# Expert stages: a seventh weight slot in the residual rows, loads in another order, the third gather ahead of the scatters

### What is the reference?

```python
h = h + y                                    # mixer output
h = h + hierarchical_moe(rmsnorm(h, norm_ffn[layer]), ...)
# inside, per expert e of group g (reference computes all tokens, gated):
a = xt @ w1[g][e]; b = xt @ w3[g][e]         # [528, 1024] @ [1024, 256]
hid = silu(a) * b * gate[e]                  # gate is zero but for a token's two experts
out += hid @ w2[g][e]                        # [.., 256] @ [256, 1024]
```

### What does the change do?

- The ring has seven slots. The seventh has no space of its own: its w1 and w3 lie in `h[:, 0:4]`, its w2 in `xn[:, 0:2]`.
- `h[:, 0:4]` is stored to DRAM (`residual_rows`) tile by tile beside the normed rows, and loaded back behind the stage's last weight loads. The combine's VectorE waits for that.
- The seventh slot's w1 and w3 are loaded right after the routing's fill, its w2 once the scatters from `xn` are done.
- In the loop SyncE issues w1 and w3 of expert e, then w2 of expert e-1, so that it waits for slots in the order in which they come free.
- There are two gather buffers, both of their own. The third gather waits only for the first pair to be turned, and stands ahead of the scatters of tiles 3 to 0.
- Extra turns take slots other than the seventh.

```diff
-RING, EARLY = 6, 4
-PAIRS, XBUF = NE // 2, 3
+RING, EARLY = 7, 4
+PAIRS, XBUF = NE // 2, 2
+EXTRA_TURNS = [n for n in range(NE, NE + 2 * AROUND) if n % RING < RING - 1][:AROUND]
...
+                if t < NT - 1:
+                    sp.dma_start(kept[P * t:P * t + P, :], h[:, t, :]).then_inc(s_kept, 16)
...
+            def place_in_rows(self, xn):
+
+                self.w1.append(h[:, 0:2, :].rearrange("p a (c f) -> p (a c) f", f=HID))
+                self.w3.append(h[:, 2:4, :].rearrange("p a (c f) -> p (a c) f", f=HID))
+                self.w2.append(xn[:, 0:2, :])
...
-                fresh = al(f"m{L}_x_fresh", [P, XBUF - 1, D])
-                xg = [*(fresh[:, b, :] for b in range(XBUF - 1)), xn[:, 0, :]]
+                fresh = al(f"m{L}_x_fresh", [P, XBUF, D])
+                xg = [fresh[:, b, :] for b in range(XBUF)]
...
+                def scatter_extras(pool, t, done):
+                    r = rows_of(t)
+                    for k in range(2):
+                        pool.indirect_dma_start(xs[:, :], bass.IndirectOffsetOnAxis(posx[0:r, k, t:t + 1], 0), xn[0:r, t, :], None,
+                                                bounds_check=SLOTS - 1, oob_is_err=False).then_inc(done, 16)
...
                         route_gpsimd(pool)
-                        for p in range(1, XBUF - 1):
+                        for p in range(1, XBUF):
                             gather(pool, p, xg, s_x)
...
-                        for t in reversed(range(tiles)):
-                            for k in range(2):
-                                r = rows_of(t)
-                                pool.indirect_dma_start(xs[:, :], bass.IndirectOffsetOnAxis(posx[0:r, k, t:t + 1], 0), xn[0:r, t, :], None,
-                                                        bounds_check=SLOTS - 1, oob_is_err=False).then_inc(s_sm if t == NT - 1 else s_sc, 16)
+                        if tiles == NT:
+                            scatter_extras(pool, NT - 1, s_sm)
                         pool.wait_ge(s_rows, 1)
-                        pool.wait_ge(s_sc, scattered)
-                        gather(pool, XBUF - 1, xg, s_x)
                         for e in range(NE):
                             p = e // 2 + XBUF
                             if e % 2 == 0 and p < PAIRS:
                                 pool.wait_ge(s_tx, p - XBUF + 1)
                                 gather(pool, p, xg, s_x)
+                            if e == 0:
+                                for t in reversed(range(NT - 1)):
+                                    scatter_extras(pool, t, s_sc)
...
                         route_sync(sp)
+                        sp.wait_ge(s_kept, 16 * (NT - 1) * (L + 1))
+                        ring.load_w13(sp, RING - 1, RING - 1)
...
-                        for e in range(RING, NE):
-                            load_tile(e, e % RING, e - RING)
-
-                        sp.wait_ge(s_sc, scattered)
+                        for e in range(RING, NE + 1):
+                            if e < NE:
+                                sp.wait_ge(s_ab, e - RING + 1)
+                                ring.load_w13(sp, e, e % RING)
+                            if e > RING:
+                                sp.wait_ge(s_y, e - RING)
+                            else:
+                                sp.wait_ge(s_sc, scattered)
+                            ring.load_w2(sp, e - 1, (e - 1) % RING)
+
...
+                        sp.wait_ge(s_ab, NE // RING * RING)
+                        for t in range(NT - 1):
+                            sp.dma_start(h[:, t, :], kept[P * t:P * t + P, :]).then_inc(s_back, 16)
...
+                        dve.wait_ge(s_back, 16 * (NT - 1) * (L + 1))
```

More of the change, by code:

```diff
@@ L152, in build @@
         ys = nc.dram_tensor("ys_rows", [SLOTS, D], F32).ap()
+        kept = nc.dram_tensor("residual_rows", [T, D], F32).ap()
         s_in, s_one, s_clear = [sem(f"input{t}_loaded") for t in range(NT)], sem("ones_set"), sem("slots_cleared")
@@ L164, in build @@
         s_xt, s_scaled = sem("rows_stored"), sem("router_scaled")
+        s_kept, s_back = sem("residual_kept"), sem("residual_back")
         gcol = sb("gain_columns", [P, KC])
@@ L441, in moe_phase @@
         def moe_phase(L, ring, scope, tiles, bank):
-            ring.place(scope, RING - EARLY)
+            ring.place(scope, RING - 1 - EARLY)
+            ring.place_in_rows(xn)
             with ExitStack() as inner:
@@ L446, in moe_phase @@
                 xgT = al(f"m{L}_xgT", [P, 2, KC, P])
-                fresh = al(f"m{L}_x_fresh", [P, XBUF - 1, D])
-                xg = [*(fresh[:, b, :] for b in range(XBUF - 1)), xn[:, 0, :]]
+                fresh = al(f"m{L}_x_fresh", [P, XBUF, D])
+                xg = [fresh[:, b, :] for b in range(XBUF)]
                 s_x = moe_sems(*(f"x_{b}" for b in range(XBUF)))
-                tail = route_phase(L, f"m{L}_", moe_sems, al, gate, xe, tiles, bank, lambda sp: ring.fill(sp, range(EARLY, RING)),
+                tail = route_phase(L, f"m{L}_", moe_sems, al, gate, xe, tiles, bank, lambda sp: ring.fill(sp, range(EARLY, RING - 1)),
                                    xgT[:, :, :, :].rearrange("p a c n -> p (a c n)"), fresh, xg, s_x)
@@ L826, in _ @@
                                 sp.dma_start(xg[b][C, :], slot_rows(xs, NE + j)).then_inc(s_xe[b], 16)
-                                load_tile(e, (NE + j) % RING, NE + j - RING)
+                                load_tile(e, EXTRA_TURNS[j] % RING, EXTRA_TURNS[j] - RING)
                         with sp.If(n_extra > AROUND):
@@ L860, in _ @@
                             with pe.If(n_extra > j):
-                                n, (q, r) = PAIRS + j, divmod(NE + j, RING)
+                                n, (q, r) = PAIRS + j, divmod(EXTRA_TURNS[j], RING)
                                 turn_x(pe, n, n % XBUF, s_xe[n % XBUF], 16 * (j // XBUF + 1), C)
@@ L896, in _ @@
                                 store_y(act, NE + j, j % 2, s_ye[j % 2])
-                        for u in range(2):
-                            act.wait_ge(s_yo[u], stored + 16 * PAIRS)
                         for j in range(AROUND):
@@ L902, in _ @@
                         with act.If(n_extra > AROUND):
+                            for u in range(2):
+                                act.wait_ge(s_yo[u], stored + 16 * PAIRS)
                             with act.Fori(AROUND, n_extra) as j:
```

### What does the profiler show before the change?

The page is one execution under the profiler, slowest core; times in us unless marked ns, Lnnn a source line. Parts: engine busy times, 40 slices in busy tenths (PEclk is TensorE's granted clock), DMA queues, the critical chain, the costliest instruction groups (busy, mean ns, idle before and its releaser), DMA issues. The chain is left out here.

```text
span 1445.5 us, 16249 instructions
## 1 busy us (share of the span) xinstructions
PE 1190.9 (82%) x6394; PEld 764.2 (53%) x6394; DVE 561.7 (39%) x1062; ACT 270.5 (19%) x510; POOL 215.4 (15%) x264
## 2 busy tenths in 40 slices
PE   6999888779779998772899987978889689977770
PEld 5784566445445555441688863334355445544530
DVE  2401486542321211114468986068153412211114
ACT  3000455421111111002221132200202101110001
POOL 1110120200042121113000002022010322211102
PEclk9999899889879999996799998989999699999995
DMA  7300039536268999975322310000029789999955
GB/s 264 108 15 0 12 98 318 187 145 254 115 249 344 418 418 417 419 326 201 108 73 73 113 63 0 0 0 1 1 84 384 268 337 418 418 417 418 405 201 197
DMA packets 73593, 299.48 MB, mean 207 GB/s; under 512 B 30013, under 2 KB 30525, under 8 KB 47208
## 3 DMA queue, kind: packets, MB, share of 16 engines
q1 hardware_dynamic: 58728, 272.36, 48.8%
q0 software_dynamic: 14464, 25.49, 4.9%
q10 hardware_dynamic: 320, 0.52, 0.2%
HBM read 291.27 MB, written 48.96 MB: 235 GB/s over the span
## 5 line engine op out<-in xcount | busy, mean ns | idle before, releaser
L724 PE MATMUL ps<-m_w,m_xgT 128*64 128x256 f32 x1056 | 250.3, 392 | 47.4 <-DMA m_w<-in_moe_w 43.1
L725 PE MATMUL ps<-m_w,m_xgT 128*64 128x256 f32 x1056 | 251.0, 393 | 0.0
L724 PEld LDWEIGHTS ps<-m_w,m_xgT 128*64 128x64 f32 x1056 | 147.0, 142 | 144.3 <-issue 86.4
L1804 PE MATMUL ps<-yT_c,c_w 128*128 128x264 f32 x640 | 148.0, 396 | 0.6 <-PEq L957 0.6
L725 PEld LDWEIGHTS ps<-m_w,m_xgT 128*64 128x64 f32 x1056 | 147.2, 142 | 0.0
L742 PE MATMUL ps<-m_w,m_hT 128*64 128x512 f32 x264 | 129.1, 612 | 16.9 <-issue 15.5
L1804 PEld LDWEIGHTS ps<-yT_c,c_w 128*128 128x128 f32 x640 | 125.0, 196 | 23.7 <-issue 1.8
L743 PE MATMUL ps<-m_w,m_hT 128*64 128x512 f32 x264 | 130.2, 617 | 0.0
L800 POOL DMA_INDIRECT ys_rows<-rows,m_y_rows x64 | 63.6, 994 | 368.1 <-DVE rows L772 367.5
L768 DVE COPY m_hT<-ps 128x128 f32<-128x128 f32 x66 | 19.2, 291 | 249.2 <-PE ps L734 249.2
L772 DVE COPY rows<-ps 128x512 f32<-128x512 f32 x66 | 45.7, 692 | 146.6 <-PE ps L743 146.6
(11 more groups left out here) (343 smaller groups left out, 1679.5 us busy)
## 6 DMA issues: line engine op xcount, KB each, us to landing
m_w<-in_moe_w SPq DMA_DIRECT2D x198, 1024.0 KB, 24.6
ys_rows<-in_zeros SPq DMA_DIRECT2D x24, 512.0 KB, 23.5
c_w<-in_wc SPq DMA_DIRECT2D x20, 512.0 KB, 3.5
a_w<-in_wa SPq DMA_DIRECT2D x13, 512.0 KB, 5.2
xs_rows<-in_zeros SPq DMA_DIRECT2D x8, 512.0 KB, 7.7
qkT<-in_a_w_out SPq DMA_DIRECT2D x8, 512.0 KB, 23.6
xt_rows<-rows SPq DMA_DIRECT2D x8, 512.0 KB, 3.1
h<-in_x SPq DMA_DIRECT2D x4, 512.0 KB, 5.8
```

Of the source, the lines that this page charges most:

```text
L724: pe.matmul(ps[C, bank, 0:HID], x[:, c, :], w1[r][:, c, :], start=c == 0, stop=c == KC - 1)
L725: last = pe.matmul(ps[UP, bank, 0:HID], x[:, c, :], w3[r][:, c, :], start=c == 0, stop=c == KC - 1)
L1804: last = pe.matmul(ps[:, 2 * s + n, 0:HT], wr[:, j % R, c, :], yT[:, c, n * HT:(n + 1) * HT], start=c == 0, stop=c == KC - 1)
```

### How fast was the old version?

| | |
|---|---|
| time, median of 3 (range) | 1438.93 us (1437.62 to 1441.92) |
| profiled execution, its own time | 1447.65 us |
| its span | 1445.5 us |
| granted TensorE clock, mean | 0.923 |
| PE busy | 1190.9 us (82%) |
| DVE, ACT, POOL busy | 561.7, 270.5, 215.4 us |
| DMA bytes | 299.48 MB, mean 207 GB/s |
| w1 and w3 products (L724, L725), busy | 250.3 and 251.0 us |
| w2 products (L742, L743), busy | 129.1 and 130.2 us |

### What was expected?

Weight loads were taken to bound the expert stages, so gains come from idle DMA time at their start. Per stage, 5 us for the slot plus about 4 us idle, less 1 us for gathers: 16 us, giving 1423 us, range 1412 to 1433.

### What happened to the run time?

New time over old: 1.019, so slower.

The changed kernel takes 1468.69 us (median of 4, 1458.26 to 1477.41) against 1440.43 us before (median of 4): a ratio of 1.019, 95% interval 1.0115 to 1.0265. It is slower. The profiled execution after is the longest of the four (1477.41 us, span 1475.3 us), so its stretches are read for where the time lies, and the size is taken from the ratio.

A forecast was written before the change was run, and what follows sets the result against it.

The forecast's parts named there:

- about 1.3 us late in each pair of experts: Expert loop: a gather takes 9.2 us to land against some 10 us until turned, issued some 2 us after an odd output.
- the weights set the pace: Expert stages: an expert's weights take 7.5 us at 418 GB/s, TensorE 6.2 to 6.5 us, so stages end with the weights.
- 1 us per stage off: Expert stages: deduction for late gathers with two buffers, taken as hidden once weight loads set the pace.
- The rival that the prediction named: Expert loops: gather lateness never hidden, 30 pairs at 1.3 us, 39 us against 18 gained, about 1460 us; slower given 0.05.
- the 18 us of gain: Two expert stages: 5 us for the seventh slot and about 4 us of recovered idle DMA time per stage.
- Idle DMA time recovered at the start of a stage: Stage start: third gather ahead of the scatters removes TensorE's 5.8 and 6.3 us waits; about 4 us gained per stage.
- The seventh slot's 5 us a stage: Stage start: two of an expert's three loads (2.1 MB, 5 us) go before the first slot is free.
- The residual rows' trip: Residual rows, 2.1 MB out and back, 5 us each way: out before the idle stretch, back behind the last weights.

### Why was the prediction wrong?

- The prediction forecast 1423 us from 1439 us, a gain of 16 us; the kernel became slower, by a ratio of 1.019 (1468.69 us against 1440.43).
- **The main cause of the outcome, and the step that failed.** The prediction saw that with two gather buffers a gather would come about 1.3 us late in each pair of experts, called that hidden once the weights set the pace, and took 1 us per stage off for it. It was not hidden. In stage 1 TensorE waited 2.2 us for each of 12 gathers (25.8 us), in stage 2 for 13 more (26.5 us), and with the clock falling to 1.2 GHz behind all but one of the first 12 a pair took about 16.5 us where it had taken 13.0. With each gather merely issued a pair earlier, and everything else of the change kept, the kernel took 1433.79 us, a ratio of 0.992: the late gathers cost 2.7% of the time, some 39 us. With the gathers' part alone put into the kernel before, it took 1467.35 us, a ratio of 1.0151, and with its gathers then issued a pair earlier 1437.48 us, 0.9925.
- Why not hidden: the prediction assumed that TensorE would run ahead of the weights, empty the ring and then be paced by them, so that a wait for rows would fall into a wait for weights. That needs a pair time clearly under the DMA's. A pair moves two experts' weights, 6.29 MB, and some 0.55 MB of rows gathered and scattered: 16.4 us at 418 GB/s, an estimate. At 16.5 us TensorE was no faster than that, so it never drew down its stock. Seven outputs were left when the first stage's weights were in, against three before.
- Size of the lateness: 1.3 us was worked out for TensorE at full clock. Measured in one lap, a pair grew by 3.5 us: 1.8 us of wait and 1.6 us of work slowed by the lower clock, for which nothing was taken. The slower work stands between a late turn and the output behind which the next gather is issued, so it makes the next gather late as well.
- The rival that the prediction named, lateness that is never hidden, is what happened. Its cost of 39 us (30 pairs at 1.3 us) equals the 39 us measured by chance, as the waits were 25 and longer; its time, 1460 us, came out too low because the 18 us of gain set against it did not come whole.
- Idle DMA time recovered at the start of a stage, by the third gather ahead of the scatters: right, and more than was forecast. With early gathers and six slots the DMA was idle for about 20 us in the first 45 us of the two stages, 34 us before, and the kernel took 1437.48 us, a ratio of 0.9925 to the kernel before on its chip, some 11 us (the medians lie 8.0 us apart); 8 us were forecast for it.
- The seventh slot's 5 us a stage: not shown. With early gathers, seven slots (ratio 0.992) and six (0.9925) can't be told apart, and the idle DMA time fell by 1 or 2 us more, not by 10. The prediction left out that this early load shares the DMA with the stage's first gather, whose rows were turned 8.3 us after issue and not 4.1. That this is what cancels the gain is argued from the two traces; no run held the load back alone.
- The residual rows' trip, "nearly nothing on the path": no cost was found. Without it the kernel took 1476.87 us, a ratio of 1.02, the same. That was measured with the late gathers in place, where experts are still left to do when the rows come back.

### What carries over to other kernels?

- When a buffer is taken from a rotation, ask where in its engine's order each transfer is issued, not only how many buffers there are. Two buffers did the work of three once each gather was issued a pair earlier.
- A small wait in each lap of a loop is hidden by another limit only if the lap with the wait is still clearly shorter than that limit's. Price the lap with the wait and the slower clock behind it, and count the stock that is left when the last load lands.

### What did the runs show of the hardware?

- A gather of 128 rows took about 9 us to land while weights kept the DMA full (9.2 us median before and after, 9.0 us with early gathers). At the start of the first stage, where the DMA had idle time, the quickest took 3.4 us with six slots. The Trainium skill ("DMA: Bandwidth & Descriptors", "Latency and other measured facts") puts the access latency of DRAM higher under load; the direction agrees, the size here is several microseconds and was not taken apart.
- Behind waits of 1.7 to 2.9 us, one in each lap of about 16.5 us, the granted clock fell to 1.2 GHz in 11 of 12 laps (mean 0.91 over 440:635 us, output products of 1.06 us). Without such waits it stayed at 1.00 at 445:520 us with early gathers, with products of 0.59 us.
